# A hybrid pooling and mLSTM decoder layer on eight cores: the sample's pooled differences behind the first tile, its down products in another PSUM bank, the first tiles' row columns right behind the numerators

## What was changed

On VectorE the four Zs operations of the sample (window sums times 1/window, minus the token) move from ahead of the tile loop to the end of tile 0, behind its out-projection adds. On GpSimd the five operations that make the sample's window sums, and the sample's head gain, move from ahead of the loop to tile 0, behind queries(1). The sample's down products go to PS[6] instead of PS[0] and no longer wait for the memory update to leave PS[0]. For the first tiles TensorE makes the row columns and spreads of tile t + 1 right behind the numerators of tile t, and VectorE copies the columns right behind den(t).

```diff
 (TensorE)
                 if t in LATE_TR:
                     xn_tr('xn', n, 128)
                     numerators(t)
+                    row_columns(t + 1)
+                    row_spread(t + 1)
                     gates(n)
                 else:
...
                     fill(t, 'g')
                     numerators(t)
+                    if t + 1 < EARLY:
+                        row_columns(t + 1)
+                        row_spread(t + 1)
                 if n < NT:
                     fm('u', n)
...
                 if t + 1 < EARLY:
-                    row_columns(t + 1)
-                    row_spread(t + 1)
                     fm('q', n)
...
             def sample_down(n):
-                te.wait_ge(S('cs_drained'), 15)
...
-                        ins = te.matmul(PS[0][:, c * 64:(c + 1) * 64], lhsT=wdn[f // 4][:, f % 4, c * 128:(c + 1) * 128],
+                        ins = te.matmul(PS[6][:, c * 64:(c + 1) * 64], lhsT=wdn[f // 4][:, f % 4, c * 128:(c + 1) * 128],
 (VectorE)
             xnt(2)
-            ve.wait_ge(S('us_sums'), 1)
-            U4, Ua4, Ub4 = [...]
-            for g, src in enumerate((Ua4[:, 0], Ub4[:, 0], Ua4[:, 2], Ub4[:, 2])):
-                samp(stt(Zs[:, g, :]..., src[:, :, 15:19], 1.0 / WIN[g], U4[:, g, :, 15:19], ALU.mult, ALU.subtract), 'zs%d' % g)
...
                 den(t)
+                if t + 1 < EARLY:
+                    columns(t + 1)
...
                 if t not in LATE_TR:
                     fill(t, 'u')
-                if t + 1 < EARLY:
-                    columns(t + 1)
                 cf(t)
...
                 out_add(t, 0)
                 out_add(t, 1)
+                if t == 0:
+                    ve.wait_ge(S('us_sums'), 1)
+                    (the four Zs operations)
                 fill(t, 'out')
...
-                    ve.tensor_copy(out=sdT..., in_=PS[0][:]).then_inc(S('sd_copied'), 1)
+                    ve.tensor_copy(out=sdT..., in_=PS[6][:]).then_inc(S('sd_copied'), 1)
 (GpSimd)
             up_block(1)
-            (copy into Us, then the sums Usa, Usb, Usa, Usb)
             ge.wait_ge(S('hgB_in'), 16)
             head_gains(0, 1)
             head_gains(1, 2)
-            head_gains(SAMP, 3)
...
                     mask(t + 1)
                     queries(t + 1)
+                if t == 0:
+                    (copy into Us, then the sums Usa, Usb, Usa, Usb)
+                    head_gains(SAMP, 3)
```

More of the change, by code:

```diff
@@ L1357, in dve_program @@
             xnt(2)
-            ve.wait_ge(S('us_sums'), 1)
-            U4, Ua4, Ub4 = [b[:].rearrange("p (g j) i -> p g j i", j=16) for b in (Us, Usa, Usb)]
-            for g, src in enumerate((Ua4[:, 0], Ub4[:, 0], Ua4[:, 2], Ub4[:, 2])):
-                samp(stt(Zs[:, g, :].rearrange("p (j t) -> p j t", t=4), src[:, :, 15:19], 1.0 / WIN[g], U4[:, g, :, 15:19],
-                         ALU.mult, ALU.subtract), 'zs%d' % g)
             W = colSw
@@ L1425, in dve_program @@
                 out_add(t, 1)
+                if t == 0:
+                    ve.wait_ge(S('us_sums'), 1)
+                    U4, Ua4, Ub4 = [b[:].rearrange("p (g j) i -> p g j i", j=16) for b in (Us, Usa, Usb)]
+                    for g, src in enumerate((Ua4[:, 0], Ub4[:, 0], Ua4[:, 2], Ub4[:, 2])):
+                        samp(stt(Zs[:, g, :].rearrange("p (j t) -> p j t", t=4), src[:, :, 15:19], 1.0 / WIN[g], U4[:, g, :, 15:19],
+                                 ALU.mult, ALU.subtract), 'zs%d' % g)
                 fill(t, 'out')
@@ L1458, in dve_program @@
                     ve.wait_ge(S('sd_filled'), 1)
-                    ve.tensor_copy(out=sdT[:].rearrange("p c t -> p (c t)"), in_=PS[0][:]).then_inc(S('sd_copied'), 1)
+                    ve.tensor_copy(out=sdT[:].rearrange("p c t -> p (c t)"), in_=PS[6][:]).then_inc(S('sd_copied'), 1)
                 if n >= 2 and half == 0:
@@ L1598, in pool_program @@
             up_block(1)
[L1599 to L1606, removed]
             ge.wait_ge(S('hgB_in'), 16)
@@ L1627, in pool_program @@
                     queries(t + 1)
+                if t == 0:
+                    ge.wait_ge(S('us_copy'), 1)
+                    ge.wait_ge(S('spool_in'), 16)
+                    ge.tensor_copy(out=Us[:, :, 15:19], in_=uSs[:].rearrange("p (a t) -> p a t", t=4)).then_inc(S('us_ready'), 1)
+                    ge.wait_ge(S('us_ready'), 1)
+                    tt(Usa[:, :, 1:19], Us[:, :, 1:19], Us[:, :, 0:18], ALU.add).then_inc(S('ss'), 1)
+                    tt(Usb[:, :, 3:19], Usa[:, 16:64, 3:19], Usa[:, 16:64, 1:17], ALU.add)._wait_ge(S('ss'), 1).then_inc(S('ss'), 1)
+                    tt(Usa[:, 32:64, 7:19], Usb[:, 16:48, 7:19], Usb[:, 16:48, 3:15], ALU.add)._wait_ge(S('ss'), 2).then_inc(S('ss'), 1)
+                    tt(Usb[:, 32:48, 15:19], Usa[:, 48:64, 15:19], Usa[:, 48:64, 7:11], ALU.add)._wait_ge(S('ss'), 3).then_inc(S('us_sums'), 1)
+                    head_gains(SAMP, 3)
                 if t + 2 < NT:
```

## The computation

```python
def block(x, pool_ctx, pos, run_mlstm, ...):
    u, q, k, v, o, ig, lf = mixer_inputs(x, norm1, w_in, b_gate)
    u_ext = jnp.concatenate([pool_ctx.astype(u.dtype), u], axis=1)
    pool_out = pool_mix(u_ext, pos, w_pool, pool_scale)   # window means (2, 4, 8, 16) minus the token, times w_pool
    h, mstate = run_mlstm(q, k, v, ig, lf)                # matrix memory, chunk by chunk
    x = x + mixer_output(pool_out, h, o, head_gain, w_out, x.dtype)
    x = x + channel_mixer(x, norm2, w_up, w_down)         # square(relu(norm(x) w_up)) w_down
    return x, u_ext[:, -POOL_CTX:], mstate
```

## The kernel as it stood

| what | value |
|---|---|
| time, median of 3 runs | 828.89 us (826.33 to 831.09) |
| time of the profiled execution | 825.5 us, span 824.4 us on its slowest core |
| TensorE (PE) busy | 760.3 us, 92% of the span |
| VectorE (DVE), ScalarE (ACT), GpSimd (POOL) busy | 49%, 44%, 21% |
| chain of work that ended last | PE 84%, issue 5%, DVE 4%, ACT 3%, DMA 2%, POOL 1% |
| PE busy, granted clock, 40 to 60 us | 16.72 of 20 us, 0.98 |
| PE busy, granted clock, 60 to 80 us | 14.43 of 20 us, 0.57 |
| PE busy, granted clock, 80 to 100 us | 15.99 of 20 us, 0.91 |
| PE busy, granted clock, 300 to 400 us | 96.20 of 100 us, 1.00 |

### Profiler output for the unedited kernel

How to read it: one execution, slowest core, us unless ns; L and a number is a source line. 1 busy time by engine, 2 the same in 40 slices (tenths; PEclk the granted TensorE clock), 3 DMA queues, 4 the chain that set the end, 5 groups by cost and what they waited for, 6 DMA issues and landing times.

```text
span 824.4 us, 19377 instructions; the slowest of 8 cores (819.3 to 824.4 us)
## 1 busy us (share of the span) xinstructions
PE 760.3 (92%) x6859; PEld 531.5 (64%) x6859; DVE 401.8 (49%) x902; ACT 358.7 (44%) x885; POOL 175.5 (21%) x228
## 2 busy tenths in 40 slices
PE   2878779999999999999999999989999999989997
PEld 2657657877877877877877777878444444464443
DVE  1555653666666766755756845633114233222212
ACT  4263665567567567567567565333001010101102
POOL 4063433133132132132131242121101010000000
PEclk9996999999999999999999999999999999989999
DMA  9998699332332332432312239989535757353411
GB/s 161 169 208 129 121 185 157 92 109 61 92 102 63 96 86 74 102 83 73 92 62 74 75 77 153 189 158 184 179 103 180 249 189 238 128 206 115 157 74 51
DMA packets 65693, 104.99 MB, mean 127 GB/s; under 512 B 23216, under 2 KB 38512, under 8 KB 63808
## 3 DMA queue, kind: packets, MB, share of 16 engines
q1 hardware_dynamic: 51344, 77.06, 29.9%
q0 software_dynamic: 13824, 26.35, 22.2%
q10 hardware_dynamic: 432, 0.35, 0.1%
HBM read 93.38 MB, written 36.70 MB: 158 GB/s over the span
## 4 chain that ended last, share of the span: by engine, by line
PE 84%; issue 5%; DVE 4%; ACT 3%; DMA 2%; POOL 1%; DVEq 0%; ACTq 0%; POOLq 0%
PE B L696 27%; PE B L374 25%; PE B L347 10%; PE B L500 7%; PE B L358 6%; DMA wk<-w_in 2%; PE B L328 1%; PE B L669 1%; PE B L381 1%; PE B L336 1%; PE B L414 1%; DVE xnT L1042 1%; ACT Dt L710 1%; PE B L660 0%; PE B L440 0%
## 5 line engine op out<-in xcount | busy, mean ns | idle before, releaser
L374 PE MATMUL B<-xn2T,wup 128*128 128x256 bf16 x2048 | 240.2, 274 | 6.4 <-ACT rr L710 3.1
L696 PE MATMUL B<-wdn,aTl 128*128 128x512 bf16 x1024 | 222.7, 379 | 0.0
L374 PEld LDWEIGHTS B<-xn2T,wup 128*128 128x128 bf16 x2048 | 197.2, 98 | 36.3 <-issue 9.9
L696 PEld LDWEIGHTS B<-wdn,aTl 128*128 128x128 bf16 x1024 | 99.5, 98 | 119.3
L1042 DVE TENSOR_TENSOR ast<-rr 128x512 bf16<-128x512 f32 x116 | 96.7, 838 | 118.1 <-ACT rr L710 109.6
L1042 DVE TENSOR_TENSOR xt<-xt,B 128x512 f32<-128x512 f32 (+1 forms) x68 | 46.6, 687 | 173.9 <-PE B L696 139.0
L710 ACT ACTIVATE rr<-B 128x512 f32<-128x512 f32 x132 | 78.2, 595 | 120.6 <-PE B L374 109.8
L710 ACT ACTIVATE junk<-xt 128x1024 bf16<-128x1024 f32 (+2 forms) x18 | 18.2, 1009 | 215.4 <-DVE xt L1042 215.4
L500 PE MATMUL B<-w_out_sb,mixT 128*128 128x512 bf16 (+1 forms) x272 | 61.6, 379 | 5.8 <-issue 2.8
L1497 POOL TENSOR_SCALAR_AFFINE_SELECT Dt<-Dt 128x512 f32<-128x512 f32 x16 | 10.5, 655 | 229.6 <-ACT Dt L710 209.9
L500 PEld LDWEIGHTS B<-w_out_sb,mixT 128*128 128x128 bf16 (+1 forms) x272 | 25.5, 98 | 40.5 <-issue 12.6
(11 more groups left out here) (232 smaller groups left out, 929.0 us busy)
## 6 DMA issues: line engine op xcount, KB each, us to landing
aTd<-ast SPq DMA_DIRECT2D x56, 256.0 KB, 2.7
aTl<-aTd SPq DMA_DIRECT2D x14, 1024.0 KB, 7.0
xt<-xp SPq DMA_DIRECT2D x16, 512.0 KB, 4.7
wup<-w_up POOLq DMA_DIRECT2D x8, 1024.0 KB, 21.4
wdn<-w_down POOLq DMA_DIRECT2D x32, 256.0 KB, 9.2
yp<-xt SPq DMA_DIRECT2D x15, 512.0 KB, 6.2
x2d<-xt SPq DMA_DIRECT2D x14, 512.0 KB, 2.9
xt<-x2d SPq DMA_DIRECT2D x14, 512.0 KB, 8.3
```

The source lines that it names most:

```text
L374: ins = te.matmul(b[:, hf * 256:(hf + 1) * 256], lhsT=wup[f // 4][:, k, (f % 4) * 128:(f % 4 + 1) * 128], rhs=xn2T[g % 2][:, k, :], start= ...
L696: ins = te.matmul(b[0:rows_, :], lhsT=av[:, f, 0:rows_], rhs=wdn[f // 4][:, f % 4, half * 512:(half + 1) * 512], start=f == 0, stop=f == 31)
```

## A guess before measuring

TensorE was taken to bound the kernel (92% busy, 84% of the chain of waits), so only its waits could pay. The sum 3.5 + 2.1 + 4.5, about 10 us off 828.9, gave 819 us, range 812 to 825.

## Timing with the edit

Run time went down by 0.79%.

| what | before | after |
|---|---|---|
| time, median of 7 runs | 829.37 us | 823.69 us |
| ratio to before, 95% interval | | 0.9921 (0.9895 to 0.9946), that is 6.6 us |
| time of the profiled execution | 825.5 us, span 824.4 us | 824.47 us, span 823.4 us |
| TensorE busy | 760.3 us, 92% | 756.7 us, 92% |
| spans of the eight cores | 819.3 to 824.4 us, mean 821.5 | 810.9 to 823.4 us, mean 816.7 |

Executions in which one die ran at a lower clock are left out of the ratios. The page shows the slowest core, and after the change the slowest core stands 6.7 us above the mean of the eight, before only 2.9 us. So the two pages alone would tell of 1 us; the rows of starts, taken on all cores, tell more.

A forecast was written before the change was run, and what follows sets the result against it.

The forecast's parts named there:

- the first wait is worth about 3.5 us net: Before tile 0's numerators, TensorE idles 8.3 us for Pt; eviction comes 6 us earlier, net about 3.5 us after costs.
- The expected 2 us of collision with the window sums: In tile 0, GpSimd's sums stretch VectorE's operations by an estimated 2 us; at 12 us, 831 us (slower: chance 0.04).
- the four Zs cost 0.54 us, not 1 to 2: At the end of tile 0, Zs stands ahead of the next tile's Pt and costs 1 to 2 us.
- a fuller clock gives back perhaps 1 us in the first tile: Between 60 and 80 us idle time left a granted clock of 0.57; a fuller one gives back perhaps 1 us.
- the earlier column copies take away 2.1 us: Ahead of the first up products, earlier column copies remove TensorE's wait for colL, 2.1 us.
- the sample's down products lose 4.5 us of waiting: At the sample's down products, bank 6 removes the 4.5 us wait for C0f; from there the chain is TensorE alone.

The follow-up runs named there:

- run 192: Not a label of a run: "run" is a verb here, 192 of TensorE's 256 short products execute without a break.

## Review

### Why the prediction was right, and where its terms were off

The time fell by 6.6 us (823.69 us; ratio 0.9921, 0.9895 to 0.9946), inside the predicted range of 812 to 825 but a third below the 10 us that the sum gave. That it is inside is in part luck: one of the three terms gave nothing, and a second was cut down by something that the prediction did not have. Main cause: the first tile's numerators no longer wait 8.3 us for the sample's pooled differences. Moved alone, these took 3.5 us off (ratio 0.9958, 0.9930 to 0.9986), with the numerators of tile 3 starting 4.5 us earlier. The second cause is the down products of the sample in a bank of their own: alone 2.5 us (0.9970, 0.9943 to 0.9998). Together 6.0 us, the measured gain within its interval; on the mean span of the eight cores they are 4.5 and 3.1 us, and the whole change 7.6. The third part, the earlier row columns, gave nothing: with them put back the kernel took 823.39 us (ratio 0.9917).

- *Step: the first wait is worth about 3.5 us net.* Right: moved alone, 3.5 us at the end, 4.5 at tile 3. The numerators start 7.8 us earlier, and ScalarE's output gates keep their eviction until 61.4 us, as the prediction said (61.3). Two of its costs were too high, though. The expected 2 us of collision with the window sums, which at 12 us would have made the kernel slower, did not show on the path: one VectorE operation (zt) took 2.19 us beside a GpSimd sum of 2.15, but VectorE still waited 1.7 us for the out-projection after it. And the four Zs cost 0.54 us, not 1 to 2, because by then the sums were done. Tile 0 grew from 19.9 us (mean of a second trace of the kernel before) to 21.9; 1.4 us of later eviction and 0.54 of Zs add up to that. Another cost was not in the sum: against the same second trace the lead is 5.9 us at the numerators of tile 1 and 4.4 at those of tile 3, while TensorE runs 6.8 us of tiles 1 and 2 at the lower level of its clock (1.2 GHz) instead of 3.4 and is 1.3 us longer busy there. So the net figure came out right with costs that partly made up for each other. The Trainium skill (SBUF — State Buffer, section "Who interferes with whom") says that a VectorE instruction with two SBUF inputs contends with a GpSimd instruction that reads SBUF, and that the port pair which the two engines share is an exclusive lock. By that rule Zs beside the head gain had to wait, and the traces agree: 1.29 us there, 0.22 when they started with GpSimd free.
- *Step: a fuller clock gives back perhaps 1 us in the first tile.* Right in kind, uneven in size. Two cores of the first trace of before, the profiled one among them, ran most of tile 0 at the lower level (1.2 GHz) after 8.3 us of idle time and took 23.2 us for it, the six others 19.5 to 20.1. On those two the clock was worth over 3 us; on the rest no gain is seen, since tile 0 is 21.8 to 22.0 us long on every core after the change: against the second trace of the kernel before TensorE is busy 1.3 us less there (16.7 for 18.0) and idles 3.4 more.
- *Step: the earlier column copies take away 2.1 us.* Wrong. That the wait stood ahead of the first up product was read rightly, and it went, but the price read off it was not the gain. Alone, the part made the kernel 2.5 us slower (ratio 1.0030, 1.0004 to 1.0056). TensorE's wait for the eviction of the u products, which the moved work had been filling, rose in the first three tiles from 0.7 to 4.0 us on the mean of the cores, so that all waits together were 10.4 us instead of 9.8; and TensorE was 2.9 us longer busy with the same instructions, since it ran at the lower level of its clock (1.2 GHz) for 14.7 us instead of 7.5.
- *Step: the sample's down products lose 4.5 us of waiting.* The mechanism was right, the size off: with bank 6 alone 2.5 us of time, and 3.4 us by the trace from the last up product to the end (2.8 in the kernel after). The 4.5 us wait went on every core. It was worth more than its length, 6.5 us, since the products behind it ran 2.0 us longer at the lower clock; but the prediction took what stands behind it for TensorE's work alone, and a gap of 1.3 to 4.2 us opened after the 192nd of the 256 short products, in which TensorE waits for its next block of instructions, with slower products behind it on four of the eight cores. With these products split in two halves around 32 long ones the gap vanished on all cores, that stretch is 6.5 us shorter than before instead of 2.8, and the kernel took 817.26 us.

What stays open: the stage in which stores and weight loads share the DMA takes 113.6 to 126.9 us from core to core, over eight traces, and in five of them the core that is longest in it is the slowest. The runs do not show whether it depends on when the cores arrive. Nor do they show why the clock is low for longer once the row columns stand behind the numerators.

### What to carry to other kernels

A wait in the profile gives its price only if what stands behind it is ready. Look at what the moved work was hiding under, and what its new place pushes back: here it hid under an eviction, and moving it turned the 2.1 us wait for its result into longer waits for that eviction. A wait that goes may also have been covering something with no semaphore, so look for gaps that end in "issue" once it has gone. Here a stretch of many short products was faster in pieces between long ones. After a long wait look at the granted clock too: what runs behind the wait can belong to its price.

### What the runs showed of the hardware

- TensorE's 256 products of 64 columns run 192 without a break (5.71 us, 30 ns each, at a granted clock of 1.00) and then stop for 1.3 to 4.2 us, on all eight cores of three kernels, with no semaphore involved. What they wait for is a block of instructions: on all 24 cores product 193 starts 1.2 to 1.5 us after a packet of 16 KiB on the instruction queue has landed (on core 6 of the kernel after the packet takes from 721.75 to 722.69 us, and the product starts at 724.12). In the kernel before, where the products start at the lower clock behind a wait of 4.5 us, that packet has landed at least 1.5 us ahead of product 193 on the seven cores that do not stop; the eighth stops for 1.0 us and goes on 1.4 us after the landing. The packet itself comes late while other traffic fills the DMA engines: in the 4 us before it starts they are at least 83% busy on all 24 cores. In the gap of core 6 (720 to 724 us; queue, packets, MB, share of 16 engines):

```profile
q1 hardware_dynamic: 370, 1.34, 97.7%
q8 instruction: 1, 0.02, 1.5%
```

The Trainium skill (Runtime: NRT & Kernel Launch, section "Instruction fetch mechanics") says that instructions come in blocks of 16 KiB and that crossing a block is mostly hidden. The block size agrees with the packet here; hidden it is not, with 1.3 to 4.2 us.

In pieces of 128 with long products between them the short products do not stop. The DMA engines were then 40 to 68% busy in the 4 us before the packet that comes between the pieces, so the runs do not separate the time that the long products give from the quieter DMA engines.

- Idle time on TensorE is paid twice where the clock falls after it. In the kernel with bank 6 alone a gap of 3.7 us was followed by 64 short products in 3.60 us instead of 2.04, at a granted clock of 0.50, and by 32 long ones in 8.03 us instead of 6.91. In the kernel before the 4.5 us wait was followed by 2.0 us of slower products.
